# First attention, iterations 0 to 2: heads handled in fours, p moved by GpSimd and turned by VectorE instead of by TensorE

**Profile.** How to read it: one execution, slowest core, us unless ns; L and a number is a source line. 1 busy time by engine, 2 the same in 40 slices (tenths; PEclk the granted TensorE clock), 3 DMA queues, 4 the chain that set the end, 5 groups by cost and what they waited for, 6 DMA issues and landing times.

```text
span 1766.0 us, 24968 instructions
## 1 busy us (share of the span) xinstructions
PE 1754.1 (99%) x8130; PEld 1443.7 (82%) x8130; DVE 1268.7 (72%) x1649; ACT 882.5 (50%) x1235; POOL 204.2 (12%) x377
## 2 busy tenths in 40 slices
PE   9999999999999999999999999999999999999998
PEld 7777778887888888888888888888888888888886
DVE  5787779777988788777678768777775655554455
ACT  6876684545444354444445455444444444444443
POOL 1111101010233332410001101000000000000000
PEclk9999999999999999999999999999999999999999
DMA  9987778555798898898998958999997765555554
GB/s 339 301 296 254 249 259 311 202 165 173 238 269 292 271 293 274 269 322 287 320 311 299 322 171 267 319 310 311 319 292 238 237 216 193 194 194 191 192 194 138
DMA packets 201711, 454.29 MB, mean 257 GB/s; under 512 B 20160, under 2 KB 31408, under 8 KB 201264
## 3 DMA queue, kind: packets, MB, share of 16 engines
q1 hardware_dynamic: 168080, 343.28, 59.8%
q0 software_dynamic: 33424, 110.19, 18.8%
q10 hardware_dynamic: 144, 0.03, 0.0%
HBM read 434.03 MB, written 12.06 MB: 253 GB/s over the span
## 4 chain that ended last, share of the span: by engine, by line
PE 95%; DVE 2%; DMA 1%; ACT 1%; issue 0%; SPq 0%; DVEq 0%; ACTq 0%
PE bank L1684 30%; PE bank L1686 30%; PE bank L1685 30%; DMA raw<-in_w_in 1%; PE bank L1850 1%; PE bank L1730 1%; PE bank L1840 1%; DVE w_lo L1070 0%; PE bank L1942 0%; PE bank L1831 0%; PE bank L1828 0%; DVE x L1097 0%; PE bank L1710 0%; DMA raw<-in_w_in_a 0%; ACT y L661 0%
## 5 line engine op out<-in xcount | busy, mean ns | idle before, releaser
L1070 DVE TENSOR_TENSOR w_lo<-raw,w_hi 128x1024 fp32r<-128x1024 f32 x605 | 732.7, 1216 | 430.6 <-ACT w_hi L657 429.9
L657 ACT ACTIVATE w_hi<-raw 128x1024 fp32r<-128x1024 f32 x605 | 634.3, 1050 | 745.9 <-PE bank L1686 649.3
L1684 PE MATMUL bank<-w_hi,h_hi 128*128 128x512 f32 x2272 | 891.0, 392 | 2.0 <-DVE w_lo L1180 1.5
L1686 PE MATMUL bank<-w_hi,h_lo 128*128 128x512 f32 x2272 | 884.7, 389 | 0.0
L1685 PE MATMUL bank<-w_lo,h_hi 128*128 128x512 f32 x2272 | 884.4, 389 | 0.0
L1684 PEld LDWEIGHTS bank<-w_hi,h_hi 128*128 128x128 f32 x2272 | 426.5, 188 | 95.3 <-issue 5.8
L1686 PEld LDWEIGHTS bank<-w_hi,h_lo 128*128 128x128 f32 x2272 | 426.5, 188 | 89.6
L1685 PEld LDWEIGHTS bank<-w_lo,h_hi 128*128 128x128 f32 x2272 | 426.6, 188 | 86.6
L541 POOL DMA_DIRECT2D ada_raw<-in_w_ada x160 | 85.3, 533 | 745.4 <-DVE acc_a L1077 523.1
L1077 DVE SCALAR_TENSOR_TENSOR acc_a<-ada_raw,cond,acc_a 128x1024 f32<-128x1024 f32 x112 | 143.2, 1279 | 6.0 <-DMA ada_raw<-in_w_ada 6.0
L1077 DVE SCALAR_TENSOR_TENSOR acc_b<-ada_raw,cond,acc_b 128x1024 f32<-128x1024 f32 x48 | 61.4, 1278 | 0.0
(11 more groups left out here) (211 smaller groups left out, 929.8 us busy)
## 6 DMA issues: line engine op xcount, KB each, us to landing
raw<-in_w_ff SPq DMA_DIRECT2D x256, 512.0 KB, 4.6
raw<-in_w_in SPq DMA_DIRECT2D x176, 512.0 KB, 5.0
ada_raw<-in_w_ada POOLq DMA_DIRECT2D x160, 512.0 KB, 5.8
raw<-in_w_in_a SPq DMA_DIRECT2D x69, 512.0 KB, 5.2
ada_more<-in_w_ada POOLq DMA_DIRECT2D x32, 512.0 KB, 6.1
raw<-in_w_out_a SPq DMA_DIRECT2D x32, 512.0 KB, 5.8
raw<-in_w_o SPq DMA_DIRECT2D x32, 512.0 KB, 5.1
raw<-in_w_moba SPq DMA_DIRECT2D x16, 512.0 KB, 5.8
```

Source lines behind the costliest of these rows:

```text
L657: act.activation(used(w_hi, turn, s), used(raw, turn, s), ACT.Copy).then_inc(hi_ready, 1)
L1070: dve.tensor_tensor(used(w_lo, turn, s), used(raw, turn, s), used(w_hi, turn, s).bitcast(F32), ALU.subtract).then_inc(lo_ready, 1)
L1684: pe.matmul(out_ap, hi, rhs_hi, start=start, stop=False)
L1686: return pe.matmul(out_ap, lo, rhs_hi, start=False, stop=stop)
```

**Starting point.**

- time, median of 3 (lowest to highest): 1766.39 us (1766.25 to 1767.20)
- the profiled execution's own time: 1767.72 us
- its span, granted TensorE clock: 1766.0 us, 0.999
- TensorE matmul busy: 1754.1 us (99%)
- VectorE busy: 1268.7 us (72%)
- ScalarE busy: 882.5 us (50%)
- GpSimd busy: 204.2 us (12%)
- DMA, mean over the span: 257 GB/s
- chain that ended last: PE 95%, DVE 2%, DMA 1%, ACT 1%
- a modulation tile (512 KB) from issue to landing, median: 5.8 us

**Task.**

```
for g in 0..3:                     # one key/value head, 8 query heads (4 pairs)
    z, q = h @ w_in_a[:, z_g], h @ w_in_a[:, q_g]
    for each of the 8 heads:
        s = q k^T * scale + bias   # only keys within the window
        p = exp(s - max(s, sink))
        o = p v / (sum(p) + exp(sink - max))
    o = o * silu(z)
y = o @ w_out_a;  x = x + rmsnorm(y, g_post)
```

**Change tried.** In iterations 0 to 2 the heads go in two batches of four. TensorE makes the scores of four heads at slots 2 and 5, into four PSUM banks. ScalarE's exp writes p, in blocks of 32 columns, into one of two buffers (the free `post_gain`, and a new `p1_blk`). GpSimd issues 16 DMAs per batch that move blocks of 32 partitions by 384 columns into a return buffer (`sums_r`, or the space of `x`, which is read again from memory before it is needed). VectorE turns each of the four heads with one 32x32 block transpose, at slots 11 and 14, and TensorE makes the outputs of four heads right behind them, in the same slots. TensorE's 128x128 transposes and ScalarE's evictions of the turned p are gone from these iterations. The modulation tiles are loaded and added at other slots, and GpSimd's loads stand between its moves. The fourth iteration keeps the old form.

```diff
 PAIRS_A = GROUP_A // 2
-STEPS = (2, 4, 6, 8, 10, 12)
-SLOT_SUMS, SLOT_GATE, SLOT_TURN = 10, 12, 14
+HEADS_BATCH = GROUP_A // 2
+SLOTS_SCORES, SLOTS_BACK, SLOTS_OUT = (2, 5), (11, 14), (11, 14)
+SLOT_SUMS, SLOT_GATE, SLOT_TURN = 9, 12, 14
 STEPS_LAST = (2, 4, 6, 8, 10, 11)
-ADA_ROWS_0, ADA_GAIN_0 = (4, 5, 6, 7), tuple(range(8, 16))
-ADA_ROWS, ADA_GAIN = (0, 1, 2, 4), (6, 8, 9, 10, 11, 13, 14, 15)
+ADA_ROWS_0, ADA_GAIN_0 = (2, 5, 5, 5), (8, 10, 11, 13, 13, 14, 14, 15)
+ADA_ROWS, ADA_GAIN = (0, 1, 1, 2), (5, 5, 8, 9, 10, 11, 13, 14)
...
-        rstd_diag = sb("rstd_diag", [P, T, P])
-        rstd_row = sb("rstd_row", [P, SEQ])
+        norm_rows = sb("norm_rows", [P, CH])
+        rstd_diag = norm_rows[:, 0:T * P].rearrange("p (t n) -> p t n", t=T)
+        rstd_row = norm_rows[:, SEQ:2 * SEQ]
         with ExitStack() as a:
...
+            p1_blk = sb("p1_blk", [P, HEADS_BATCH * MASK_W], on=a)
...
+        p1_blocks = (p_blk, p1_blk[:, :])
+        p1_backs = (p_back, x[:, 0, 0:HEADS_BATCH * MASK_W])
+        p1_heads = (p1_t[:, 0, :], p1_t[:, 1, :], post_gain[:, 4 * MASK_W:5 * MASK_W], norm_rows[:, 0:MASK_W])
+        p1_moved = [sem(f"p1_moved{b}") for b in range(2)]
+        x_again = sem("x_again")
+        p1_t_last = sem("p1_t_last")
...
-        def move_p(eng, j, i):
-            eng.dma_start(p_back[j * QUAD:(j + 1) * QUAD, i * MASK_W:(i + 1) * MASK_W],
-                          p_blk[i * QUAD:(i + 1) * QUAD, j * MASK_W:(j + 1) * MASK_W]).then_inc(p2_moved, 16)
+        def move_p(eng, blocks, back, moved, j, i):
+            eng.dma_start(back[j * QUAD:(j + 1) * QUAD, i * MASK_W:(i + 1) * MASK_W],
+                          blocks[i * QUAD:(i + 1) * QUAD, j * MASK_W:(j + 1) * MASK_W]).then_inc(moved, 16)
...
+            def move_heads1(i, b):
+                pool.wait_ge(p1_ready, i * GROUP_A + (b + 1) * HEADS_BATCH + 2)
+                if i:
+                    pool.wait_ge(p1_t_ready, (2 * i - 1 + b) * HEADS_BATCH)
+                for q in range(QUADS):
+                    for r in range(QUADS):
+                        move_p(pool, p1_blocks[b], p1_backs[b], p1_moved[b], q, r)
+            def load_units(i, units):
...
-            with pool.Fori(0, CHUNKS - 1) as i:
-                load_ahead(i, range(12))
-            load_ahead(CHUNKS - 1, range(4 - ADA_AHEAD))
-            pool.wait_ge(h_lo_ready, H_NORM0 + UPT)
+            for i in range(CHUNKS - 1):
+                if i == 0:
+                    pool.wait_ge(ada_done, UPT // 2 + 1)
+                    load_units(i, range(ADA_AHEAD, 5))
+                    move_heads1(i, 0)
+                    load_units(i, range(5, 8))
+                    move_heads1(i, 1)
+                    load_units(i, range(8, 16))
+                else:
+                    load_units(i, range(4, 8))
+                    move_heads1(i, 0)
+                    load_units(i, range(8, 10))
+                    move_heads1(i, 1)
+                    load_units(i, range(10, 16))
+            pool.wait_ge(p1_t_ready, 2 * (CHUNKS - 1) * HEADS_BATCH)
+            for t in range(T):
+                pool.dma_start(x[:, t, :], x_in[t * P:(t + 1) * P, :]).then_inc(x_again, 16)
+            pool.wait_ge(o1_ready, (CHUNKS - 1) * PAIRS_A + 2)
             load_gain(0, g_post)
...
+            def attn1_exp_blocks(i, k):
+                act.wait_ge(neg1_ready, i * GROUP_A + k + 1)
+                blocks = p1_blocks[k // HEADS_BATCH].rearrange("p (j h b d) -> p h b j d", j=QUADS, h=HEADS_BATCH, b=3)
+                dst = blocks[:, k % HEADS_BATCH]
+                act.activation(dst[:, 0], s1[:, k % 2, 0:P].rearrange("p (j d) -> p j d", j=QUADS), ACT.Exp,
+                               bias=neg_cur[:, k, 0:1], scale=SCALE_A, accum_out=l_cur[:, k, 0:1])
+                act.activation(dst[:, 1:3], s1[:, k % 2, P:MASK_W].rearrange("p (b j d) -> p b j d", b=2, j=QUADS), ACT.Exp,
+                               bias=neg_cur[:, k, 1:2], scale=SCALE_A, accum_out=l_cur[:, k, 1:2]).then_inc(p1_ready, 1)
+            def keep_batch(i, b):
+                act.wait_ge(o1_ready, i * PAIRS_A + 2 * b + 4)
+                act.activation(o_t[:, 2 * b:2 * b + 2, :], two(banks[SCORES + b][:, :]), ACT.Copy).then_inc(o1_kept, 2)
+            def batch_slot(i, n):
+                if n == 0:
+                    for j in range(2):
+                        bias(i, j)
+                if n == 1:
+                    turn_q1(i)
+                for b, at in enumerate(SLOTS_SCORES):
+                    first = b * HEADS_BATCH
+                    if n == at + 1:
+                        attn1_exp_blocks(i, first)
+                        bias(i, first + 2)
+                    if n == at + 2:
+                        attn1_exp_blocks(i, first + 1)
+                        bias(i, first + 3)
+                        attn1_exp_blocks(i, first + 2)
+                    if n == at + 3:
+                        attn1_exp_blocks(i, first + 3)
+                        if b == 0:
+                            for k in range(2):
+                                bias(i, HEADS_BATCH + k)
+                if n == SLOT_SUMS:
+                    sink_share(i)
+                    z_sigmoid(i, i * 2 + TURN_ZQ)
+                if n == SLOTS_OUT[0] + 1:
+                    keep_batch(i, 0)
             def attn1_front(i, m):
                 if 1 <= m <= PAIRS_A:
-                    act.wait_ge(p1_turned, i * PAIRS_A + m + 1)
+                    act.wait_ge(p1_turned, m)
                     act.activation(p1_t_flat[:, 0:CH], banks[TURNED][:, :], ACT.Copy)
-                    act.activation(p1_t_flat[:, CH:2 * MASK_W], out_half(m + 1), ACT.Copy).then_inc(p1_t_ready, 1)
+                    act.activation(p1_t_flat[:, CH:2 * MASK_W], out_half(m + 1), ACT.Copy).then_inc(p1_t_last, 1)
                 if m < PAIRS_A:
                     attn1_exp(i, 2 * m)
                 if m >= 2:
-                    act.wait_ge(o1_ready, i * PAIRS_A + m - 1)
+                    act.wait_ge(o1_ready, i * PAIRS_A + m + 1)
                     act.activation(o_t[:, m - 2, :], out_half(m), ACT.Copy).then_inc(o1_kept, 1)
...
-                for s in range(UPT):
-                    split(i * 2 + TURN_ZQ, s + AHEAD)
-                    attn1_slot(i, s, STEPS, SLOT_SUMS, SLOT_GATE)
-                for s in range(UPT):
-                    split(i * 2 + TURN_ZQ + 1, s + AHEAD)
-                    attn1_slot(i, UPT + s, STEPS, SLOT_SUMS, SLOT_GATE)
+                for n in range(2 * UPT):
+                    if n == SLOTS_OUT[1] + 1:
+                        keep_batch(i, 1)
+                    split(i * 2 + TURN_ZQ + n // UPT, n % UPT + AHEAD)
+                    batch_slot(i, n)
...
-            def attn1_scores(i, j):
+            def attn1_scores(i, j, last=False):
                 h = i * GROUP_A + j
+                scores = banks[SCORES + j % (2 if last else HEADS_BATCH)]
                 dve.wait_ge(bias_ready, h + 1)
                 dve.wait_ge(s1_ready, h + 1)
-                dve.wait_ge(p1_turned, i * PAIRS_A + j // 2 + 1)
+                if last and j >= 2:
+                    dve.wait_ge(p1_turned, j // 2)
+                else:
+                    dve.wait_ge(p1_ready, h + 1)
                 if j == 0:
                     dve.wait_ge(heads_cur, i + 1)
                 dve.sem_inc(s1_seen, 1)
                 for t, (c0, c1) in enumerate(((0, P), (P, MASK_W))):
-                    ins = dve.tensor_tensor_reduce(s1[:, j % 2, c0:c1], banks[SCORES + j % 2][:, c0:c1],
+                    ins = dve.tensor_tensor_reduce(s1[:, j % 2, c0:c1], scores[:, c0:c1],
...
+            def turn_p1(i, b):
+                dve.wait_ge(p1_moved[b], i * MOVES + MOVES)
+                dve.wait_ge(o1_ready, i * PAIRS_A + 2 * b + 2)
+                returned = p1_backs[b].rearrange("p (i h b d) -> p h b i d", i=QUADS, h=HEADS_BATCH, b=3)
+                for k in range(HEADS_BATCH):
+                    dve.transpose(p1_heads[k], returned[:, k]).then_inc(p1_t_ready, 1)
+            def batch_slot(i, n):
+                here = [b * HEADS_BATCH + 2 * half for b, at in enumerate(SLOTS_SCORES) for half in range(2) if n == at + 1 + half]
+                for j in here:
+                    attn1_scores(i, j)
+                if n in SLOTS_BACK:
+                    turn_p1(i, SLOTS_BACK.index(n))
+                split(i * 2 + TURN_ZQ + n // UPT, n % UPT + AHEAD)
+                for j in here:
+                    attn1_scores(i, j + 1)
+                if n == SLOT_SUMS:
+                    sums1(i)
+                if n == SLOT_GATE:
+                    gate_o(i)
...
-                    attn1_slot(i, n, STEPS, SLOT_SUMS, SLOT_GATE, i * 2 + TURN_ZQ + n // UPT)
+                    batch_slot(i, n)
                     if n == SLOT_GATE:
                         set_heads(i + 1)
                     if n == SLOT_TURN + 1:
                         gate_turned(i)
-                    if n in rows_at:
```

(89 more changed lines are left out.)

**Predicted.** The prediction took TensorE to bound this stage: 1766.4 us, less 9.4 us for removed transposes and interruptions, plus 4.0 us of waits, gives 1761.0 us. It predicted 1761 us, range 1756.5 to 1767.

**After the run.** The kernel needs nearly the same time, 0.32% more.

The kernel got slower: 1773.09 us median (1771.62 to 1774.41, 7 runs) against 1767.20 us for the kernel before on the same chip. The ratio is 1.0032, with a 95% interval of 1.0022 to 1.0041. The profiled execution has a span of 1772.5 us.

What follows compares the result with a forecast made beforehand.

Steps and rivals of the forecast that it cites:

- What leaves TensorE's queue shortens the kernel: Iterations 0 to 2: TensorE bounds the stage, so removed transposes and interruptions save 9.4 us gross, 3.1 us per iteration.
- The 0.2 us: Weight products on TensorE: estimated saving per avoided interruption; 9 fewer interruptions give 1.8 us.
- TensorE waits for a turn: Outputs at slot 14 wait for VectorE's turn there, 1 to 2 us per iteration, more in iteration 0; 4 us in all.
- Late moves and DMA pressure: GpSimd's 8 us of moves per batch delay modulation tiles, perhaps VectorE before slot 14; DMA share above 0.9, no late weight.
- The slower side: Whole kernel: slower than the kernel before, given a chance of 0.13.
- The alternative in the prediction: VectorE and DMAs run out together; each iteration waits 4 us or more for moved p, modulation tiles and w_lo; 1770 us.
- the prediction's own count: VectorE per iteration: 45.09 us busy plus 4.4 us for eight transposes makes 49.5 us of a 52.7 us period.

**Why the prediction was wrong.**

**The main cause.** The changed kernel is 5.9 us slower because TensorE waits 12.0 us for VectorE's turns of p, and then runs 4.3 us worth of work at a lower clock, which together outweigh 10.9 us of real savings. The turns are late because VectorE's strictly ordered work in slots 10 to 14 (an iteration has 16 slots, the gaps between units of weights) does not fit: a hole of 2.6 us, 3.8 us in the first iteration (w_hi held up on ScalarE behind the table load and the sigmoid), and modulation tiles of 1.2 us each stand ahead of them. With only the sums and the sigmoid put back one slot, the waits fell to 7.6 us and the kernel took 1766.2 us; with the modulation tiles of slot 13 also moved behind the second turn, and all the work still there, it took 1760.8 us, against 1767.3 us for the kernel before on the same chip.

**What leaves TensorE's queue shortens the kernel: right, and slightly undersized.** The prediction took 3.1 us per iteration (four turns of 0.63 us and three fewer interruptions of 0.2 us), 9.4 us in all. Iteration 2, which kept its full clock, shows 3.6 us: 55.90 us, less 3.66 us of waits, against 55.87 us. The 0.2 us was an estimate for which the prediction gave no row. The trace of the kernel before bears it out: around a gap consecutive products start 0.32 and 0.31 us apart instead of 0.23 us, 0.17 us in all. In the kernel with the sums at slot 10 and the tiles of slot 13 moved, the sum closes as well: 6.6 us faster, with 3.1 to 4.0 us of waits ahead of outputs (one of them, recorded as 1.20 us, is doubtful), makes 9.7 to 10.6 us.

**TensorE waits for a turn: right in kind, wrong in place and size.** The prediction put the wait at slot 14 and gave it 4 us in all. It was 12.0 us, 10.1 of them at slot 11, where none was forecast. The step that failed is this term of the sum, 4.0 us for the waits: it came from VectorE's durations added up, as if VectorE worked without gaps up to slot 11. The trace of the kernel before already had a wait of VectorE of 2.61 us for w_hi, behind the same sigmoid, at slot 11:

```profile
151.47 1.22 DVE L1070 TENSOR_TENSOR w_lo<-raw,w_hi 128x1024 fp32r<-128x1024 f32 x1 [2.61 <-ACT w_hi L657]
```

It cost nothing before: TensorE was busy for all of the 55.86 us of that iteration, as the weights were prepared three units ahead. The change put a direct handover at slot 11 (turn and product in the same slot), and moved the sigmoid one slot earlier, so that the gap came at slot 10, just ahead of the first turn. The gap could be seen before the change; the prediction added durations and did not place them in order.

**The two turns were treated apart.** Moving only TensorE's first outputs from slot 11 to slot 12 changed nothing (1774.2 us): the waits at slot 14 became 4.6, 3.4 and 3.4 us. When the consumer no longer waits at the first place, it arrives earlier at the second. What has to get shorter is the producer's sequence up to the last handover.

**The clock: not forecast.** The sum had no term for it. Behind TensorE's waits of 4.09 and 2.99 us in the first two iterations the granted clock was 0.65 for 7.5 us and 0.63 for 4.6 us, which means a part of each stretch at 1.2 GHz instead of 2.4 GHz. Consecutive products started 0.43 us apart where it was 0.50, and 0.23 us apart at 1.00. That is 2.6 + 1.7 = 4.3 us, more than a third again on top of the waits. The Trainium skill, page "TensorE: Matmul & The Clock Gate", section "Part 1: The HAM clock gate (the "warmup" mystery)", says that "the default state is throttled, and activity releases the throttle"; these rows agree, since the clock was 1.00 in the 6 to 7 us ahead of each of these two waits, when TensorE was busy all the time, and fell in the first wait (mean 0.80 over its 4.1 us) or behind it (the second). Behind the wait of 2.98 us in the third iteration it stayed at 1.00.

**Late moves and DMA pressure: named as a risk, and not real.** The DMA share did rise above 0.9, as forecast (0.95 in the iteration that had 0.82). But with all 96 moves left out, which brought the share down to 0.83 over the three iterations, the kernel still took 1772.7 us. The 16 issues of a batch took GpSimd 7.9 us, as forecast, and in the second iteration the first batch had landed 4.5 us or more ahead of its turn (issued by 140.4 us, 6.4 us at the longest to land, turn at 151.3 us).

**The slower side was given too little.** The alternative in the prediction, VectorE and the DMAs running out together for 1770 us, had VectorE right; the DMAs had no part in it. A chance of 0.13 did not fit a stretch in which, by the prediction's own count, VectorE was to be busy for 49.5 of 52.7 us with two handovers at fixed places.

The table of sigmoid adds 1.28 us to the gap. The Trainium skill, page "ScalarE: Activation LUTs", section "What ACT_TABLE_LOAD costs", gives about 1283 ns for the load and a further 1380 ns or so for a drain. The load took 1283 ns here; from its start at 145.42 us to the start of the sigmoid at 146.72 us there are 1.30 us in all, so the trace does not show the second part at this place, and the measurement decides.

**What to carry to other kernels.**

When work moves off the critical engine, the gain is what it took there, and the price is the arrival time of what replaces it. So lay out the producer's instructions in order, with their present waits, up to each handover, since a share of busy time hides a gap that costs nothing today. Waits that cost nothing before a change are the first place to look: a hole of 2.6 us on VectorE was harmless while TensorE drew on work prepared three units ahead, and cost 3 us per iteration as soon as TensorE needed VectorE's result in the same slot. And to shorten such a chain, take work out from ahead of the handover on the producer; a later place for the consumer only moved the wait.

**What the runs showed of the hardware.**

- A wait of 2 to 4 us can cost TensorE more than its length. Behind 4.09 and 2.99 us of idleness the clock was lower for a while (4.3 us lost in two of them); behind 2.98 us in the next iteration it stayed at 1.00. With the moves of p left out, the wait of 2.99 us in that next iteration was followed by 0.64 over 4.7 us. In the run with sums at slot 10 and outputs at slot 12, a wait of 1.90 us was followed by 0.75 over 6.7 us in one iteration and by 1.00 in another. So the same wait may or may not cost clock.
- The 32 x 32 block transpose of 128 x 384 fp32 on VectorE took 0.53 to 0.57 us, and GpSimd issued 16 DMAs in 7.87 us. Sixteen moves and four transposes turn four heads, and at a DMA share of 0.9 and over 290 GB/s the traffic of the moves had no measurable effect: the ratio to the kernel before was 1.0030 without them and 1.0032 with them.
